# A routed expert stage: third product one block late, rows added by DMA, last block in fp32, router weights stacked

**Profile.** One profiled execution on the slowest core, in us unless ns is written; L12 is line 12 of the kernel. 1 busy time (PEld: TensorE's weight loads), 2 busy tenths in 40 slices (PEclk: granted clock), 3 DMA queues, 4 the chain that ended last, 5 costly groups with the idle time before them and its releaser, 6 DMA issues.

```text
span 1536.3 us, 21471 instructions
## 1 busy us (share of the span) xinstructions
PE 1412.6 (92%) x8389; PEld 1207.3 (79%) x8390; DVE 733.3 (48%) x826; ACT 636.2 (41%) x955; POOL 174.7 (11%) x273
## 2 busy tenths in 40 slices
PE   5999999899988888999999888999999999999980
PEld 4789998688944447999887558998888888888870
DVE  6545406612055552327402422358564455885557
ACT  6223314211166662117322421245454544875553
POOL 2000012000044440000000000001111111221110
PEclk7999999999999999999999989999999999999995
DMA  4111100111000013214211010177786666997678
GB/s 146 55 55 55 30 26 1 55 55 55 1 1 0 1 54 139 83 33 160 72 39 30 0 41 28 70 265 277 263 330 232 218 218 224 383 398 263 241 280 328
DMA packets 95530, 200.06 MB, mean 130 GB/s; under 512 B 4252, under 2 KB 39192, under 8 KB 95464
## 3 DMA queue, kind: packets, MB, share of 16 engines
q1 hardware_dynamic: 87640, 171.49, 30.9%
q0 software_dynamic: 7824, 27.64, 4.8%
HBM read 173.43 MB, written 25.69 MB: 130 GB/s over the span
## 4 chain that ended last, share of the span: by engine, by line
PE 83%; DVE 7%; issue 4%; ACT 4%; POOL 1%; DMA 1%; SPq 0%; POOLq 0%; DVEq 0%; ACTq 0%
PE psum L1524 15%; PE psum L1525 14%; PE psum L1526 14%; PE psum L1860 9%; PE psum L1851 6%; PE psum L1853 6%; PE psum L1852 6%; PE psum L1775 2%; PE psum L1706 2%; PE psum L1833 1%; PE psum L1707 1%; PE psum L1511 1%; ACT work L858 1%; PE psum L1878 1%; PE psum L1716 1%
## 5 line engine op out<-in xcount | busy, mean ns | idle before, releaser
L1524 PE MATMUL psum<-w_split,act_split 128*128 128x256 f32 x896 | 256.5, 286 | 10.8 <-DVE act_split L1250 5.0
L1526 PE MATMUL psum<-w_split,act_split 128*128 128x256 f32 x896 | 255.4, 285 | 0.0
L1525 PE MATMUL psum<-w_split,act_split 128*128 128x256 f32 x896 | 255.4, 285 | 0.0
L1524 PEld LDWEIGHTS psum<-w_split,act_split 128*128 128x128 f32 x896 | 174.1, 194 | 12.8 <-DVE act_split L1250 5.9
L1851 PE MATMUL psum<-act_split,xT_split 128*128 128x256 f32 (+1 forms) x576 | 183.3, 318 | 0.4 <-DVE xT_split L1435 0.4
L1853 PE MATMUL psum<-act_split,xT_split 128*128 128x256 f32 (+1 forms) x576 | 183.4, 318 | 0.0
L1852 PE MATMUL psum<-act_split,xT_split 128*128 128x256 f32 (+1 forms) x576 | 183.4, 318 | 0.0
L1525 PEld LDWEIGHTS psum<-w_split,act_split 128*128 128x128 f32 x896 | 174.1, 194 | 0.1
L1526 PEld LDWEIGHTS psum<-w_split,act_split 128*128 128x128 f32 x896 | 173.9, 194 | 0.0
L1524 PE MATMUL psum<-act_split,w_split 128*128 128x512 f32 x384 | 152.0, 396 | 9.3 <-DVE w_split L991 9.3
L1525 PE MATMUL psum<-act_split,w_split 128*128 128x512 f32 x384 | 151.4, 394 | 0.0
(11 more groups left out here) (308 smaller groups left out, 2361.1 us busy)
## 6 DMA issues: line engine op xcount, KB each, us to landing
expert_raw_b<-in_w_e SPq DMA_DIRECT2D x64, 1024.0 KB, 8.4
expert_raw_a<-in_w_e SPq DMA_DIRECT2D x32, 1024.0 KB, 5.9
arena<-in_w_in SPq DMA_DIRECT2D x14, 1024.0 KB, 5.1
arena<-in_x SPq DMA_DIRECT2D x16, 512.0 KB, 6.8
arena<-expert_rows SPq DMA_DIRECT2D x16, 512.0 KB, 9.7
arena<-in_w_out SPq DMA_DIRECT2D x4, 1024.0 KB, 5.3
arena<-in_w_mk SPq DMA_DIRECT2D x4, 1024.0 KB, 5.2
arena<-in_w_mv SPq DMA_DIRECT2D x4, 1024.0 KB, 5.3
```

The source lines that it names most:

```text
L1524: te.matmul(o, lhs(0, k), rhs(0, k), start=(k == 0), stop=False)
L1525: te.matmul(o, lhs(0, k), rhs(1, k), start=False, stop=False)
L1526: last = te.matmul(o, lhs(1, k), rhs(0, k), start=False, stop=(k == n - 1))
```

**Old kernel.**

| | before |
|---|---|
| median of 3 runs | 1537.4 us (1535.79 to 1537.89) |
| the profiled execution's own time | 1538.02 us |
| its span in the trace | 1536.3 us |
| TensorE busy (matmul) | 1412.6 us, 92% |
| VectorE busy | 733.3 us, 48% |
| ScalarE busy | 636.2 us, 41% |
| GpSimd busy | 174.7 us, 11% |
| mean DMA traffic | 130 GB/s |
| mean granted clock of TensorE | 0.964 of full speed |

**Computes.**

```python
p_g = softmax(t @ w_rg + b_rg)                  # 4 groups, top 1
e_logits = (t @ w_re + b_re)                    # 16 experts, top 2 in the group
gate = onehot_g * p_sel * e_gate                # per token and expert, 2 nonzero
for g in range(N_GROUPS):
    a = einsum('nd,edf->nef', t, w_e1[g])
    u = einsum('nd,edf->nef', t, w_e3[g])
    y = y + einsum('nef,efd->nd', silu(a) * u * gate[:, g, :, None], w_e2[g])
x = x + y
out = rmsnorm(x, ln_final)
```

**Patch.**

- The third product of a block is issued one block later, between the x transposes and the transposes of the hidden rows. The parts of its weights are therefore made later too, and again for every block.
- The second product writes one bank of 512 columns in place of two halves of 256 columns.
- The gate of each row is brought into block order by further small matmuls and is applied at the eviction. The scatter becomes an indirect DMA that adds to the residual rows in DRAM; tokens then need one load each in the tail in place of three, and no additions on VectorE.
- The last block's third product takes its operands unsplit in fp32.
- The router's weights are stacked (high parts in rows 0 to 19 of the output, low parts in rows 32 to 51), so that a router product takes two passes; its two results are transposed apart and added.
- Arithmetic for the gates moves ahead, and the order of norms and splits before the router changes.

```diff
-    x1_d = nc.dram_tensor("x1_rows", (SEQ, D), F32).ap().rearrange("(t p) d -> t p d", p=P)
+    sum_d = nc.dram_tensor("summed_rows", (SEQ + P, D), F32).ap()
+    x1_d = sum_d.rearrange("(t p) d -> t p d", p=P)
     out_d = out[0].rearrange("(t p) d -> t p d", p=P)
...
+                for q in range(4):
+                    sp.wait_ge(e_lo, e * 4 + q + 5)
+                    load_piece(e + 2, q)
+                for q in range(4, NQ):
+                    sp.wait_ge(w2_kept, e * 2 + q - 3)
                     load_piece(e + 1, q)
-            sp.wait_ge(y_stored, 16)
...
             sp.dma_start(gfin, t["ln_final"].rearrange("(a d) -> a d", a=1).broadcast_to([P, D])).then_inc(gfin_in, 16)
-            sp.wait_ge(e_lo, E * NQ)
+            tot = sp.value_load(cum_i[0:1, E - 1:E], min_val=E, max_val=MAXB)
+            sp.wait_ge(y_stored, (tot + 2) * 16)
             for i in range(NT):
                 sp.dma_start(x1[:, i, :], x1_d[i]).then_inc(x_in[i], 16)
...
+            def add_rows(ready, y=yb):
+                if ready is not None:
+                    pool.wait_ge(ready, 1)
+                g.indirect_dma_start(out=sum_d, out_offset=bass.IndirectOffsetOnAxis(ap=rows[:, 1:2], axis=0),
+                                     in_=y, in_offset=None, compute_op=ALU.add).then_inc(y_stored, 16)
...
+            with pool.Fori(0, tot - 3) as b:
+
+                pool.wait_ge(xt_ready, b + 3)
+                rows_of(0, b + 3, b * 2 + 2)
                 gather_tokens(rows[:, 0:1])
-
-                pool.wait_ge(y_evac, b + 2)
-                rows_of(1, b, b * 2 + 2)
-                g.indirect_dma_start(out=y_d, out_offset=bass.IndirectOffsetOnAxis(ap=rows[:, 1:2], axis=0),
-                                     in_=yb, in_offset=None).then_inc(y_stored, 16)
+                pool.wait_ge(y_evac, b + 3)
+                rows_of(1, b, b * 2 + 3)
...
+            def w2_hi_part(e, q, b):
+                act.wait_ge(moe_in[q], (e + 1) * 16)
+                act.wait_ge(y_ready, b + 1)
+                a(eparts[q][0], eraw[q], ACT.Copy).then_inc(w2_hi, 1)
...
+            def y_out(b):
+
+                act.wait_ge(y_ready, b + 1)
+                act.wait_ge(y_stored, (b + 1) * 16)
+                a(yb.rearrange("p (b n) -> p b n", b=2), psum[:, 2:4, :], ACT.Copy,
+                  scale=gate_of[:, bass.ds(b, 1)]).then_inc(y_evac, 1)
...
-                for q in range(2):
-                    act.wait_ge(ht_ready, b * 2 + (q + 1))
-                    a(hhTs[0][:, KF // 2 * q:KF // 2 * (q + 1), :],
-                      psum[:, 6 + q, F // 2:F].rearrange("p (k s) -> p k s", k=KF // 2),
-                      ACT.Copy).then_inc(hhT_hi, 1)
+                if end:
+                    act.wait_ge(ht_ready, b + 1)
+                    act.wait_ge(y_ready, b + 1)
...
-                    for q in range(4, NQ):
-                        expert_hi(nxt, q)
+                y_out(b)
+                act.wait_ge(ht_ready, b + 1)
+                a(hhTs[0], psum[:, 6, :].rearrange("p (k s) -> p k s", k=KF), ACT.Copy).then_inc(hhT_hi, 1)
+                for q in range(4, NQ):
+                    w2_hi_part(e, q, b)
                 act.reg_add(blk, blk, 1)
...
+            gate_cols = gates.unsqueeze(3).broadcast_to(hot)
+            link(v.tensor_tensor(block_gate[:, :, :, 0, :], block_hot, gate_cols, ALU.mult))
+            link(v.tensor_tensor(block_hot, block_hot, gate_cols, ALU.mult))
+            v.tensor_tensor(block_gate[:, :, :, 1, :], block_hot, block_gate[:, :, :, 0, :].bitcast(F32),
+                            ALU.subtract).then_inc(gates_hot, 1)
...
+            def w2_lo_part(e, q, b, keep):
+                dve.wait_ge(w2_hi, b * 2 + (q - 3))
+                dve.wait_ge(moe_in[q], (e + 1) * 16)
+                dve.wait_ge(y_ready, b + 1)
+                v.tensor_tensor(eparts[q][1], eraw[q], eparts[q][0].bitcast(F32), ALU.subtract).then_inc(w2_lo, 1)
+                if not keep:
+                    dve.wait_ge(w2_lo, b * 2 + (q - 3))
+                    dve.sem_inc(w2_kept, 1)
...
+                    for q in range(2, 4):
                         expert_lo(nxt, q, b)
+                dve.wait_ge(ht_ready, b + 1)
+                dve.wait_ge(hhT_hi, b + 1)
+                v.tensor_tensor(hhTs[1], psum[:, 6, :].rearrange("p (k s) -> p k s", k=KF),
+                                hhTs[0].bitcast(F32), ALU.subtract).then_inc(hhT_done, 1)
+                for q in range(4, NQ):
+                    w2_lo_part(e, q, b, nxt is None)
                 dve.reg_add(blk, blk, 1)
...
             def router(q):
+                o = psum[0:100, q, 0:2 * P]
                 pe.wait_ge(hT_part, 2 * (JF + 2 * (q + 1)))
-                last = product(psum[0:100, q // 2, (q % 2) * 2 * P:(q % 2 + 1) * 2 * P], lambda z, k: rpadS[z][:, k, :],
-                               lambda z, k: hS[z][:, k, 2 * q * P:2 * (q + 1) * P], KD)
-                if q % 2:
-                    last.then_inc(rt_pe, 1)
+                for k in range(KD):
+                    for z in range(2):
+                        last = te.matmul(o, rstack[:, k, :], hS[z][:, k, 2 * q * P:2 * (q + 1) * P],
+                                         start=(k == 0 and z == 0), stop=(k == KD - 1 and z == 1))
...
-            keep_busy(36)
+            pe.wait_ge(gates_hot, 1)
+            for c in range(2):
+                for i in range(NT):
+                    last = te.matmul(psum[:, 6, NB:3 * NB], place_hot[:, c, i, :],
+                                     block_gate[:, c, i, :, :].rearrange("p z b -> p (z b)"),
+                                     start=(c == 0 and i == 0), stop=(c == 1 and i == NT - 1))
+            last.then_inc(gates_summed, 1)
+            keep_busy(20)
...
-                        te.matmul(o, xTs[0][:, k, :], w[0][:, k, cols], start=(k == 0), stop=False)
-                        te.matmul(o, xTs[0][:, k, :], w[1][:, k, cols], start=False, stop=False)
-                        last = te.matmul(o, xTs[1][:, k, :], w[0][:, k, cols], start=False, stop=(k == KD - 1))
+                        te.matmul(o, xTs[0][:, k, :], w[0][:, k, :], start=(k == 0), stop=False)
+                        te.matmul(o, xTs[0][:, k, :], w[1][:, k, :], start=False, stop=False)
+                        last = te.matmul(o, xTs[1][:, k, :], w[0][:, k, :], start=False, stop=(k == KD - 1))
                 return last
...
+            def out_product(b):
+
+                pe.wait_ge(hhT_done, b + 1)
+                pe.wait_ge(w2_lo, b * 2 + 2)
+                pe.wait_ge(y_evac, b + 2)
                 for c in range(2):
-                    for k in ks:
-                        last = te.matmul(psum[:, 2 + c, :], hhTs[z][:, k, :], w2s[zw][:, k, c * BANK:(c + 1) * BANK],
-                                         start=(k == 0 and z == 0 and zw == 0), stop=stop and k == KF - 1)
-                return last
-
...
-                in_product(psum[:, 0, :], w1s, e, 0, slice(0, F)).then_inc(a_ready, 1)
-                pe.wait_ge(hh_done, b * 2 + 2)
-                for q in range(2):
-                    cols = slice(F // 2 * q, F // 2 * (q + 1))
-                    in_product(psum[:, (1, 7)[q], 0:F // 2], w3s, e, 2, cols).then_inc(u_ready, 1)
+                in_product(psum[:, 0, :], w1s, e, 0).then_inc(a_ready, 1)
+                pe.wait_ge(hh_done, b + 1)
+                in_product(psum[:, 1, :], w3s, e, 2).then_inc(u_ready, 1)
+
+            def hh_transposes(b):
+                pe.wait_ge(hh_done, b + 2)
+                for k in range(KF):
+                    last = te.transpose(psum[:, 6, k * P:(k + 1) * P], hh[:, k * P:(k + 1) * P], ident[:])
+                last.then_inc(ht_ready, 1)
+
+            def block_pe(b, e, first=False):
+                in_products(b, e)
                 pe.wait_ge(xb_in, (b + 2) * 16)
                 for q in range(2):
-
-                    pe.wait_ge(hh_done, b * 2 + (q + 3))
-                    for k in range(KF // 2 * q, KF // 2 * (q + 1)):
-                        last = te.transpose(psum[:, 6 + q, (k % 2 + 2) * P:(k % 2 + 3) * P], hh[:, k * P:(k + 1) * P], ident[:])
-                    last.then_inc(ht_ready, 1)
                     x_transposes(q)
-                pe.wait_ge(e_lo, e * NQ + NQ)
-                pe.wait_ge(y_evac, b + 1)
-                for q in range(2):
-                    pe.wait_ge(hhT_hi, b * 2 + (q + 1))
-                    ks = range(KF // 2 * q, KF // 2 * (q + 1))
-                    out_part(ks, 0, 0)
-                    out_part(ks, 0, 1)
-                pe.wait_ge(hhT_done, b + 1)
-                out_part(range(KF), 1, 0, stop=True).then_inc(y_ready, 1)
-                pe.reg_add(blk, blk, 1)
-
-            with pe.Fori(0, E) as e:
-                n_more = pe.value_load(nb_i[0:1, bass.ds(e, 1)], min_val=0, max_val=NT - 1)
-                with pe.Fori(0, n_more + 1) as _j:
-                    block_pe(e)
+                if not first:
```

(139 more changed lines are left out.)

186 lines of the change are left out of this document (89 added, 97 removed).

**After the run.** The kernel now needs 0.74% less time.

| | before | changed |
|---|---|---|
| median of 6 runs each | 1536.95 us | 1525.53 us (1522.33 to 1530.82) |
| ratio to before, 95% interval | | 0.9926 (0.9908 to 0.9944) |
| the profiled execution's own time | 1538.02 us | 1524.39 us |
| its span | 1536.3 us | 1522.4 us |
| first router matmul to first expert product | 45.3 us | 45.1 us |

The kernel is faster by 11.4 us (0.7%). The three stages are read from the timeline of TensorE and from the chain. The stretch ahead of the router, which the change hardly touches, differs by another 2.8 us between these two traces; it differs as much among the runs of this study (the first router matmul started between 1008.1 and 1012.9 us), so nothing is read from it. The part behind the last product is 11.3 us shorter, and from the first router matmul on the whole is 11.1 us shorter, so that part accounts for all of it.

A forecast was written before the change was run, and what follows sets the result against it. The prediction took TensorE to bound the expert stage; loop -5, tail -12.5, add wait +1, router -2 and adds' reads +1.5 sum to -17, rounded to -18 for small waits removed: 1519 us, range 1507 to 1531.

The forecast's parts named there:

- The tail: Last matmul to the end: 32 us against 44.6, so -12.5 us; waiting for the previous add gives 1 us back.
- The adds in the loop: Run of one-block experts: the adds' extra reads cost +1.5 us where the queues are full.
- The place: Where the adds were to cost time: the run of one-block experts, with full queues.
- The reason given, 0.5 MB more read a block: Expert loop: the adds also read 0.5 MB a block where queues are full, +1.5 us.
- The loop: 24 expert blocks: about -5 us, from wider second-product matmuls, less the last block's dearer fp32 product and its waits.
- The column count: Second product: 24 matmuls of 512 columns for 48 of 256 save 0.31 us a block, 7.4 us in all.
- moving the third product one block back gains little: Expert loop: the move gains little by itself, since waits there are already hidden.
- The last fp32 product: Last block's third product: 8.1 us in place of 5.5, with about 1 us of waits before it.
- waits in that loop are already hidden: Expert loop: waits cost nothing there, so moving the third product gains little; the loss is split columns.
- The router and what stands behind it: Router: three exposed quarters drop 2.9 us; second transposes, added sum and gate tables return about 1; -2 us.
- the 1 us that the forecast gave to tables and transposes: Router: second transposes, the added sum and gate tables return about 1 us of the 2.9 us saved.

**Why the prediction came out right, and where its terms did not.**

The measured 1525.5 us lie within 1507 to 1531, 6.5 us above the forecast of 1519. The main cause of the gain is the tail, as forecast: behind the last product 33.4 us are left where 44.7 were. The loop's gain was forecast and did not come.

**The tail (forecast -12.5 and +1 us; measured -11.3).** This step held. The time from the last product to the end fell from 44.7 to 33.4 us. With nothing but the tail's loads and additions cut from the kernel before, the time fell by 15.4 us, to 1521.9: that alone is at least what the change brought. Three sizes inside were off and largely cancelled: an add landed in 6.15 us where 5 was estimated; from the first x load to the end of the last norm it took 16.4 us, not 19 (ScalarE's norm ran at 1.61 us a tile, not 1.9, behind loads that set the pace of the first tiles); and the last stores took 7.2 us to drain, not 3.

**The adds in the loop (forecast +1.5 us; measured 2.1 in the changed kernel's trace, one pause of TensorE near 1400 us of the span).** The place held: where one-block experts follow each other the queues are full, and an add takes more of them than a scatter. The reason given, 0.5 MB more read a block, is not what the profile counts: packets, bytes and the bytes read from HBM are the same with and without adding, but GpSimd's queue was busy for 7.1% of the 16 engines' span in place of 4.6%, about 1.6 us of all 16 engines an add (an estimate from these shares). At a share of 1.04 the kernel moved 365 GB/s with adds and 399 with plain scatters. With plain scatters the pause was gone; of the five traces with adds one had none, that of the kernel with its second product put back to halves. But its size is not one number, for two reasons. The weight loads, not TensorE, seem to set when it ends: it ended 349.5 us behind the first expert product in the changed kernel, and 349.9 us in the two runs whose second block was 1.6 us faster, in which TensorE waited 2.9 and 3.0 us there in place of 1.1. And behind the longer waits the clock fell (means of 0.68 and 0.50 in the next 5 us, where 0.50 is 1.2 GHz throughout), so that these pauses cost 4.8 and 6.0 us in place of 2.1. With plain scatters throughout, the kernel took 1520.2 us, so adding in the DMA costs 5.3 us in all; 3.3 us of it show in the tail of the trace.

**The loop (forecast -5 us; measured +0.5, the pause included).** The column count was right: 17.73 us a block in place of 18.06, and with the second product put back to halves 18.05 us and 1530.4 us in all. That moving the third product one block back gains little held as well: 18.05 us with the move and the halves, against 18.06 us in the kernel before, which has the halves and not the move. The last fp32 product was cheaper than forecast, 7.15 us for 16 records at a clock of 1.00; the forecast's 8.1 us came from a row of the cross-attention, of whose matmuls part ran at the lower clock (means of 0.87, 0.71 and 0.90 in three of the four windows that hold them). The step that failed is "waits in that loop are already hidden". It was read from a full block, and the first block has no third product any more: nothing covers the splits between its transposes and the next block's products. The first two intervals are 15.61 and 19.31 us where the work alone is 12.2 and 17.73. Of these 5.0 us, 3.4 are waits (2.9 by the rows below, the rest lost in starting again behind them) and 1.6 are a fallen clock: TensorE was busy 2.4 of 5 us, and the next window shows a mean granted clock of 0.66, so part of it ran at 1.2 GHz. In two runs in which the clock stayed at 1.00 there (one with idle transposes in the hole, one without), the second interval was 17.7 us. The waits themselves, in the changed kernel (who waited for what: us in total, times, longest us):

```profile
PE psum L1918 <- DMA arena<-normed_rows,slot_of: 2.6, 1, 2.6
PE psum L1934 <- DVE xT_split L1507: 1.9, 2, 1.4
PE psum L1963 <- DVE arena L1533: 1.5, 1, 1.5
PE psum L1948 <- DVE w_split L1494: 1.1, 1, 1.1
```

The L1918 row is the wait for the first gather, L1963 and the longer wait of L1934 are the hole of the first block (VectorE makes two weight splits ahead of the hidden rows, and then the low part of x), and L1948 and the other 0.5 us of L1934 stand in the pause near 1400 us.

**The router and what stands behind it (forecast -2 us; measured -0.2).** Two terms were missing and cancelled. The router took 5.6 us less, not 2.9: 2.5 us are the dropped pass (with eight matmuls a product put back the router took 14.1 us against 11.6). The other 3.1 us came with the new order of norms and splits, which the forecast gave nothing: a wait of 2.2 us for a split, and the clock that fell behind it (means of 0.82 and 0.76), stand in the kernel before and not in the changed one with its third pass put back (0.6 us, 1.00). Behind it, the splits of the first expert's weights were moved ahead of the wait for the row tables, so the loads of the next expert left at 1043.0 us instead of 1052 and ran beside the first gather. It took 8.4 us to land, against 5.5 with those loads held back and 4.4 in the kernel before; TensorE waited, and the first product started 3.6 us later than with the loads held back (1054.73 against 1051.17 us). From the end of the router to the issue of that gather it took 20.4 us in place of 19.6, near the 1 us that the forecast gave to tables and transposes; from there to the first product it took 13.1 us in place of 8.5. That a faster stage frees a buffer, and so starts a transfer that hits another, was not asked.

The ledger of the loop, from the starts of the blocks: 21 intervals shorter by 0.33 us give -6.9 us; the pause +2.1; the first two intervals, which now hold one third product less, -1.3 where -6.3 were to be had; and the end, which now holds one more, +6.6. The sum is +0.5 us.

The wider scatter of the changed kernel (1522.3 to 1530.8 us; 1535.8 to 1539.1 before) is about as large as the spread of the pause and of the second interval among the traces; that the one makes the other was not tried. Which part of a DMA engine an add occupies longer no run shows.

The Trainium skill's "FP8 and Floating Point Precision" counts four passes for a product in true fp32 (section "TensorE Precision Notes"); the trace agrees, with 7.15 us for 8 matmuls, 0.89 us each, against 0.227 us for one pass.

**What to carry to other kernels.**

Read the serial stretch behind the last product first: here its loads and additions, 39 us with TensorE idle, held more than all the shaving inside a loop that was already dense. When work is moved one iteration later, cost the first and the last iteration apart, since the one that loses it has nothing to hide its waits or to hold the clock. And when a split or a copy moves earlier, ask which transfer it releases and what is in flight then; adding in the DMA costs its longer landing where it ends the chain (3.3 us here) and time of the DMA engines everywhere, which is felt where the queues are full.

**What the runs showed of the hardware.**

- An indirect add of 128 rows of 4 KB to DRAM took 6.15 us to land with nothing else under way, a plain scatter 3.35 us; GpSimd issued them in 1.59 and 0.98 us. Packets and bytes in the profile were the same, but GpSimd's queue was busy for 7.1% in place of 4.6% of the 16 engines' span. At a DMA share of 1.04, 365 GB/s were moved with adds and 399 without.
- A product of two fp32 operands of 128x128 and 128x512 left two records and took 0.89 us at full clock, 3.9 times the 0.227 us of one fp32r pass. The three passes of the kernel before took 5.5 us where this took 7.15; whether it paid by sparing the splits was not tried.
- Two loads of 1 MB from SyncE beside a gather of 0.5 MB from GpSimd stretched the gather from 5.5 to 8.4 us.
